# Stick-breaking attention: score and value products of two heads in one TensorE step, and another static schedule

## The edit

The score products of both heads become one step that issues them back to back, and so do the value products, where the two heads alternate for each tile of 128 keys. The element work (`sl`, `sw`) and the transposes (`s2`) stay by head, in streams of their own. The pair step waits for both heads. The scheduler gets a fixed lead for each stream (`ahead`), which is added to the remaining work when it chooses; several step times in its model are altered, and some lanes are shared in another way. The arithmetic is the same.

```diff
@@ -294,7 +294,7 @@
             if at[k] < len(l) and l[at[k]][0] != "need":
                 t = begin(k)
                 if t < math.inf:
-                    heads.append((max(t, free[model(l[at[k]])[1][0][0]]), -left[k][at[k]], len(flight), k))
+                    heads.append((max(t, free[model(l[at[k]])[1][0][0]]), -left[k][at[k]] - ahead[k], len(flight), k))
         if not heads:
             assert all(i == len(l) for i, l in zip(at, lists)), "streams wait for each other"
             return order, {s: (begins[s], ends[s]) for s in begins}
@@ -759,8 +759,8 @@
         def query_steps():
             yield from all_ahead()
             for ht in range(4):
-                for h in range(2 if ht else 0):
-                    yield ("need", ("scored", ht - 1, h))
+                if ht:
+                    yield ("need", ("scored", ht - 1))
                 yield ("back", SB_Q + ht)
                 yield ("back", SB_K + ht)
                 yield ("done", ("queries", ht))
@@ -774,8 +774,7 @@
                 yield ("done", ("values", ht))
                 yield ("back", SB_G + ht)
                 for half in range(2):
-                    for h in range(2):
-                        yield ("need", ("half", ht, half, h))
+                    yield ("need", ("half", ht, half))
                     yield ("sot", ht, half)
                     yield ("done", ("sot", ht, half))
                 yield ("osq", ht)
@@ -783,28 +782,55 @@
                 yield ("onorm", ht)
                 yield ("smix", ht)
 
+        def pair_steps():
+
+            for ht in range(4):
+                for n, item in enumerate(STICK):
+                    if n == 0:
+                        yield ("need", ("queries", ht))
+                    for h in range(2 if n or ht else 0):
+                        yield ("need", ("arg", *((ht, n - 1) if n else (ht - 1, len(STICK) - 1)), h))
+                    yield ("s1", ht, *item)
+                    yield ("done", ("s1", ht, n))
+                    if n:
+                        yield from value_steps(ht, n - 1)
+                yield ("done", ("scored", ht))
+                yield from value_steps(ht, len(STICK) - 1)
+
+        def value_steps(ht, n):
+            if n == 0:
+                yield ("need", ("values", ht))
+            if n == 0 and ht:
+                yield ("need", ("sot", ht - 1, 1))
+            if STICK[n] == (4, 1):
+                yield ("need", ("sot", ht, 0))
+            for h in range(2):
+                yield ("need", ("turned", ht, n, h))
+            yield ("s3", ht, *STICK[n])
+            yield ("done", ("valued", ht, n))
+            if STICK[n] in ((3, 0), (7, 0)):
+                yield ("done", ("half", ht, STICK[n][0] // 4))
+
         def head_steps(h):
 
             for ht in range(4):
-                yield ("need", ("queries", ht))
-                yield ("s1", ht, *STICK[0], h)
                 for n, item in enumerate(STICK):
+                    yield ("need", ("s1", ht, n))
+                    if n >= 2 or ht:
+                        yield ("need", ("turned", *((ht, n - 2) if n >= 2 else (ht - 1, n + len(STICK) - 2)), h))
+                    yield ("sl", ht, *item, h)
                     for part in range(3):
                         yield ("sw", ht, *item, h, part)
-                    if n + 1 < len(STICK):
-                        yield ("s1", ht, *STICK[n + 1], h)
-                    if n + 2 == len(STICK):
-                        yield ("done", ("scored", ht, h))
+                    yield ("done", ("arg", ht, n, h))
+
+        def turn_steps(h):
+            for ht in range(4):
+                for n, item in enumerate(STICK):
+                    yield ("need", ("arg", ht, n, h))
+                    if n or ht:
+                        yield ("need", ("valued", *((ht, n - 1) if n else (ht - 1, len(STICK) - 1))))
                     yield ("s2", ht, *item, h)
-                    if n == 0:
-                        yield ("need", ("values", ht))
-                    if n == 0 and ht:
-                        yield ("need", ("sot", ht - 1, 1))
-                    if item == (4, 1):
-                        yield ("need", ("sot", ht, 0))
-                    yield ("s3", ht, *item, h)
-                    if item in ((3, 0), (7, 0)):
-                        yield ("done", ("half", ht, item[0] // 4, h))
+                    yield ("done", ("turned", ht, n, h))
 
         def modulation_steps():
             for b in range(1, len(MODS)):
@@ -824,7 +850,7 @@
                 return [("w", step[1])], [("ACT", 1.1), ("DVE", 1.2)]
             if kind == "back":
                 ct = step[1]
-                lane = ("raw", SHIFTED.index(ct) % 2) if ct in SHIFTED else "values" if SB_V <= ct < SB_G else ("from", ct)
+                lane = ("raw", SHIFTED.index(ct) % 2) if ct in SHIFTED else "values" if SB_V <= ct < SB_G else ("from", ct - (ct - IN_G) % 4)
                 return [lane], [("SP", 4.0)]
             if kind == "shift":
                 return ["prep", ("raw", SHIFTED.index(step[1]) % 2)], [("DVE", 2.3)]
@@ -836,17 +862,17 @@
                 if kind == "keep":
                     return [], parts + ([("DVE", 0.7)] if ct in range(IN_G, SB_Q) or ct >= SB_G else [])
                 return [("raw", SHIFTED.index(ct) % 2)], parts
-            if kind in ("s1", "sw", "s2", "s3"):
+            if kind in ("s1", "sl", "sw", "s2", "s3"):
                 width = item_shape(*step[2:4])[1] / BANK
-                h = step[4]
+                h = step[4] if kind in ("sl", "sw", "s2") else None
                 item = ("item", h, STICK.index(step[2:4]) % 2)
                 return {
-                    "s1": lambda: ([("z", h), item, ("see", ("from", SB_K + step[1]))],
-                                   [("PE", 0.1 + 0.43 * width), ("ACT", 0.45 + 1.35 * width)]),
+                    "s1": lambda: ([("z", 0), ("z", 1), ("see", ("from", SB_K))], [("PE", 0.1 + 1.07 * width)]),
+                    "sl": lambda: ([("z", h), item], [("ACT", 0.45 + 1.35 * width)]),
                     "sw": lambda: ([("z", h), item], [[("DVE", 0.25 + 0.6 * width)], [("DVE", 0.15 + 1.15 * width)],
                                                       [("DVE", 0.25 + 0.6 * width), ("ACT", 0.15 + 0.45 * width)]][step[5]]),
                     "s2": lambda: ([item, ("turned", h)], [("PE", 0.1 + 0.45 * width), ("DVE" if h else "ACT", 0.15 + 0.45 * width)]),
-                    "s3": lambda: ([("turned", h), ("see", "values")], [("PE", 0.1 + 0.45 * width)]),
+                    "s3": lambda: ([("turned", 0), ("turned", 1), ("see", "values")], [("PE", 0.1 + 0.9 * width)]),
                 }[kind]()
             head = [("head", step[-1])]
             heads = [("head", 0), ("head", 1)]
@@ -866,9 +892,9 @@
                 "ktok": lambda: (["c"], [("PE", 0.5), ("ACT", 0.5)]),
                 "btok": lambda: (["c"], [("PE", 0.5), ("ACT", 0.5)]),
                 "inv": lambda: ((heads if step[3] == 1 else heads + [slot] if step[3] == 0 else [("see", slot)]),
-                                [("PE", 0.9), ("DVE", 3.0 if step[3] == 0 else 1.5)]),
-                "lvl": lambda: (head, [("PE", 0.9), ("ACT", 0.6)]),
-                "lvl2": lambda: (head, [("PE", 1.8), ("DVE", 1.5)]),
+                                [("PE", 1.0), ("DVE", 3.0 if step[3] == 0 else 1.5)]),
+                "lvl": lambda: (head, [("PE", 1.1), ("ACT", 0.6)]),
+                "lvl2": lambda: (head, [("PE", 2.1), ("DVE", 1.5)]),
                 "lvl3": lambda: (head + [slot], [("PE", 0.9), ("DVE", 0.8)]),
                 "c0": lambda: (["c"], [("DVE", 0.1)]),
                 "c1": lambda: (["c", slot], [("PE", 0.5), ("DVE", 0.4)]),
...
@@ -898,8 +924,12 @@
                 return ("in", step[-2]), 1, step[0] != "part" and step[-1] == NB - 1
             return None, 0, False
 
-        by1, at1 = timed([inverse_steps(), chain_steps(), y_steps(), split_steps(), prep_steps(), ahead_steps(), query_steps(),
-                          stick_steps(), head_steps(0), head_steps(1), modulation_steps()], model1, BANKS1, 5, weights1, 4, 4.0)
+        streams1, ahead1 = zip(
+            (inverse_steps(), -270), (chain_steps(), 70), (y_steps(), 200), (split_steps(), 0),
+            (prep_steps(), 200), (ahead_steps(), 0), (query_steps(), 200), (stick_steps(), 0),
+            (pair_steps(), 200), (head_steps(0), -200), (head_steps(1), -200), (turn_steps(0), 0),
+            (turn_steps(1), 140), (modulation_steps(), 50))
+        by1, at1 = timed(streams1, model1, BANKS1, 5, weights1, 4, 4.0, ahead1)
         order1 = list(at1)
         sends1 = sorted((s for s in order1 if s[0] in ("ws", "back", "mod")), key=lambda s: at1[s][0] - (0.0 if s[0] == "back" else 4.0))
         pool1 = sorted((s for s in order1 if s[0] in ("keep", "rmix", "smix") or s[0] == "inv" and s[3] == 0),
@@ -1154,13 +1184,15 @@
                     t.wait_ge(*is_back(SB_V, step[1]))
```

(35 more changed lines are left out.)

## The computation

```python
def stick_breaking_group(p, sb_g):
    q, k, v, g = jnp.split(p, 4, axis=-1)
    ...
    def block(args):                      # one block of 128 queries
        z = jnp.einsum('bhqd,bhkd->bhqk', q_blk, k).astype(jnp.float32) * scale
        mask = k_pos[None, :] < q_pos[:, None]
        log_1m = jnp.where(mask, jax.nn.log_sigmoid(-z), 0.0)
        after = lax.cumsum(log_1m, axis=3, reverse=True) - log_1m
        attn = jnp.where(mask, jnp.exp(jax.nn.log_sigmoid(z) + after), 0.0)
        return jnp.einsum('bhqk,bhkd->bhqd', attn.astype(v.dtype), v)
    ...
```

## Where the time went without the edit

| | before |
|---|---|
| time, median of 3 (lowest to highest) | 3378.64 us (3378.16 to 3384.53) |
| profiled execution: its time, its span | 3381.43 us, 3379.6 us |
| granted TensorE clock, mean | 0.911 |
| TensorE (PE) busy | 2909.2 us, 86% |
| VectorE (DVE) busy | 1769.5 us, 52% |
| ScalarE (ACT) busy | 1109.8 us, 33% |
| chain that ended last: PE, DVE, ACT | 77%, 12%, 5% |

### Profiler output for the unedited kernel

How to read it: one execution, slowest core, us unless ns; L and a number is a source line. 1 busy time by engine, 2 the same in 40 slices (tenths; PEclk the granted TensorE clock), 3 DMA queues, 4 the chain that set the end, 5 groups by cost and what they waited for, 6 DMA issues and landing times.

```text
span 3379.6 us, 38170 instructions
## 1 busy us (share of the span) xinstructions
PE 2909.2 (86%) x15940; PEld 2264.4 (67%) x15940; DVE 1769.5 (52%) x2701; ACT 1109.8 (33%) x1737; POOL 75.6 (2%) x142
## 2 busy tenths in 40 slices
PE   6999988988889988758779788887696899999995
PEld 4788766766667753347668667676444788888884
DVE  2111167676788762333634625536324576676675
ACT  5211223333555541333424325334213122222212
POOL 0000010000000000000000000000000000000000
PEclk9999988988889988879889889898797899999997
DMA  5222231213010013100010010010301111111111
GB/s 214 84 97 100 88 125 63 100 44 104 22 44 1 32 38 156 68 7 32 20 37 26 13 49 20 16 47 14 125 0 44 38 50 56 44 38 57 57 32 50
DMA packets 52155, 190.34 MB, mean 56 GB/s; under 512 B 5777, under 2 KB 6161, under 8 KB 51985
## 3 DMA queue, kind: packets, MB, share of 16 engines
q1 hardware_dynamic: 44640, 161.18, 13.6%
q0 software_dynamic: 7344, 26.74, 1.9%
HBM read 156.96 MB, written 30.93 MB: 56 GB/s over the span
## 4 chain that ended last, share of the span: by engine, by line
PE 77%; DVE 12%; ACT 5%; issue 2%; DMA 1%; SPq 0%; POOL 0%; POOLq 0%; DVEq 0%; ACTq 0%
PE bank L430 75%; PE bank L1171 1%; DVE z L1389 1%; PE bank L2036 1%; DVE w_r L2225 1%; DVE states_hi L2325 1%; DVE X L2195 1%; DMA ow<-w_out 0%; ACT L423 0%; DVE ot L2218 0%; DMA w<-w_ada 0%; DVE z L1380 0%; PE bank L1023 0%; DVE z L1395 0%; DMA ht<-mix_kept 0%
## 5 line engine op out<-in xcount | busy, mean ns | idle before, releaser
L430 PE MATMUL bank<-X_r,wp 128*128 128x512 f32 x1408 | 435.1, 390 | 0.0
L430 PEld LDWEIGHTS bank<-X_r,wp 128*128 128x128 f32 x1408 | 265.5, 189 | 55.5
L430 PE MATMUL bank<-h_low,wh 128*128 128x512 f32 x640 | 262.6, 410 | 23.9 <-DVE w_r L2225 23.9
L430 PE MATMUL bank<-hT_low,wp 128*128 128x512 f32 x704 | 275.5, 391 | 7.0 <-DVE hT_low L2700 7.0
L430 PE MATMUL bank<-h_high_r,w_r 128*128 128x512 f32 x640 | 255.1, 399 | 0.0
L430 PE MATMUL bank<-h_high_r,wh 128*128 128x512 f32 x640 | 254.6, 398 | 0.0
L430 PE MATMUL bank<-wd,fa 128*128 128x512 f32 x1056 | 244.8, 393 | 10.2 <-issue 9.0
L1693 DVE TENSOR_TENSOR prod<-bank,rows 128x512 f32<-128x512 f32 x208 | 142.5, 685 | 181.2 <-PE bank L430 181.2
L430 PEld LDWEIGHTS bank<-wd,fa 128*128 128x128 f32 x1056 | 200.1, 190 | 53.3 <-issue 9.4
L430 PE MATMUL bank<-h_low,w 128*128 128x512 f32 x528 | 209.7, 397 | 2.1 <-DVE w_r L1217 2.1
L430 PE MATMUL bank<-h_high,w 128*128 128x512 f32 x528 | 209.2, 396 | 0.0
(11 more groups left out here) (439 smaller groups left out, 5453.0 us busy)
## 6 DMA issues: line engine op xcount, KB each, us to landing
w<-w_ada SPq DMA_DIRECT2D x60, 512.0 KB, 5.6
w<-w_up SPq DMA_DIRECT2D x44, 512.0 KB, 3.7
w<-w_hg SPq DMA_DIRECT2D x40, 512.0 KB, 3.2
w<-w_in SPq DMA_DIRECT2D x33, 512.0 KB, 3.3
ahead_kept<-ahead POOLq DMA_DIRECT2D x29, 512.0 KB, 3.5
w<-w_down SPq DMA_DIRECT2D x22, 512.0 KB, 3.2
raw<-ahead_kept SPq DMA_DIRECT2D x9, 512.0 KB, 5.6
mixT<-mix_kept SPq DMA_DIRECT2D x8, 512.0 KB, 7.0
```

The source lines that it names most:

```text
L430: return t.e.matmul(o, lhsT, rhs, start=start, stop=stop, skip_group_check=True)
```

## Expected

TensorE was taken as the busiest engine of the mixers stage (720 of 825 us); 35 us saved on scores plus 35 on values made 70, of which 60 to 65%, 45 us, was gain: 3334 us, range 3298 to 3364.

## Timing with the edit

Faster: a run takes 3.2% less time than it did.

The changed kernel takes 3270.22 us (median of 4 runs, 3269.44 to 3271.84), the kernel before beside it 3378.4 us: a ratio of 0.9676, 95% interval 0.9663 to 0.9689. The gain is 108 us, where 45 us were forecast.

A forecast was written before the change was run, and what follows sets the result against it.

The forecast's parts named there:

- the new leads and step times I count as neutral: Mixers stage: the scheduler's new stream leads and altered step times were given no gain or loss in the sum.
- short waits of TensorE: Mixers stage: TensorE's idle time is spread over many short waits, so saved TensorE time shortens the stage, not one for one.
- What is saved on TensorE: Mixers stage: pairing saves about 35 us of 84 on scores, alternating heads about 35 of 81.5 on values; 70 us together.
- What of it reaches the end: Mixers stage: 60 to 65% of the 70 us, 45 us, becomes gain; VectorE limits, pair waits and recurrence holes take the rest.
- The way to the other side: Mixers stage: coupled heads demand VectorE and ScalarE together, the delayed recurrence ends alone, about 3395 us; chance of slower 0.06.

The follow-up runs named there:

- that kernel, with the attention done early: The kernel before with only the change's leads and new inverse step times, score and value products still by head: 3359.23 us, ratio 0.9937.

## Looking back

### Why the prediction was half of the gain

**The main cause is the new order of the steps, not the shorter products.** The forecast was 45 us of gain; the gain is 108 us. A kernel with the split streams, the leads and the step times of the change, but with every score and value product still a step of its own head, took 3307 us against 3381 us before: 74 us. Pairing the products then brings the 37 us to 3270. With the overlap of the pairs fully undone in the order of the change, by products that take in both heads, the kernel took 3292, so of those 37 us about 22 are the overlap on TensorE. The other 15 are what is left over: joined steps and the other order that they give, which no run parts. By the 95% intervals of the ratios the 74 us are uncertain by some 8 us, the 22 by some 7 and the 15 by some 10.

**The step that failed: "the new leads and step times I count as neutral".** The term was put at nothing, and with the split of the streams, for which the prediction has no term at all, it measured 74 us. It was said without a row that bears on it. The rows showed short waits of TensorE spread over the stage, and the prediction took them as given, a share of the stage that would eat part of any saving. They are a property of the order, and the order was what the diff replaced.

**What is saved on TensorE: right in kind, 9 us short in size.** The prediction put scores at 84 us with 35 saved, and values at 81.5 us with 35 saved; measured were 86.2 us with 40 and 81.5 us with 39.5 saved. Two heads on the two halves of the array, rows for the scores and columns for the values, take the time of one: 1.13 us for a pair of scores of 512 keys against 1.12 for a single one, and 1.09 us for a value pair against 1.09. The Trainium skill, page TensorEngine Tiling (Array Packing), section Key Properties, says that different tiles can execute weight loads and matmuls in parallel; this case's trace agrees, with those numbers.

**What of it reaches the end: the share about right, the sum it was taken of not.** The prediction expected 60 to 65% of 70 us, 45 us. The pairing with all that it brings was worth 37 us, the overlap alone, in one order, 22 us. Against the busy times of the two groups of products that is little: 22 of 61.5 us, 36%. But TensorE's busy time over the whole execution grew by only 36 us (2807.6 to 2843.3) when the overlap was undone, and 22 of 36 is 61%; without pairing it was 57 us higher (2864.6), and 37 of 57 is 65%. The busy times of groups that run into each other can't be added up as time of the engine. That the share comes out so near is partly luck, with differences uncertain by 7 us and more, and it does not save the sum, which lacked the 74 us.

**The way to the other side was real.** The prediction priced an order that leaves one body of work alone at the end at 3395 us, but with the recurrence last. Pairing and split streams without leads took 3402 us, and the whole change with only the lead of the inverse at 0 took 3387; in both the attention was last. Which body is last matters: the recurrence alone kept TensorE 96% busy at a clock of 1.00 over 138 us, and that kernel, with the attention done early, was still 22 us faster than before. The attention alone kept it 56% busy at 0.56 over 198 us. The attention has to be spread under the recurrence. That both end together is not enough: in the kernel before the recurrence's last state came at 1251 us and the last value product at 1256, and with unsplit streams and leads found anew, at 3342 us, at 1212 and 1209. In the kernel of 3307 us the attention was done at 1116 and the recurrence at 1180.

**Why the leads are needed.** The scheduler chooses by the remaining work of a stream. By its own figures, worked out while the program is built, a head's stream before had 337 us left at its start, the inverse 572. Splitting the attention into products, element work and transposes, each stream counted from its longest successor, lowers that to 263, so the inverse wins more often and the attention is left over; the new step times raise the inverse to 620. The lead of -270 on the inverse puts this right; in the finished order it is worth 117 us. The lead of the preparation, which moves its first part under the projections, is worth 28 us. These two do not add up with the rest, since each is measured against the finished order.

**Where the 74 us show in the trace.** In that kernel the scores and values still take 156 us of TensorE, 12 less than before, yet the stage is 92 us shorter, of which 14 are paid back beside the projections. TensorE's idle time in it fell from 91 to 54 us, and its busy time by 55 us: 12 in those products, about 7 in preparation that moved beside the projections, and the rest over many groups whose work is the same. The clock is 0.97 in place of 0.90, and one group of 768 instructions of the inverse takes 106.7 us and not 113.6, a mean of 285 ns in place of 302. So this order was paid twice, in idle time and in shorter instructions; no run holds the order and alters the clock, but within the changed kernel the same pair of scores took 2.08 us at a granted clock of 0.50 and 1.13 us at 1.00.

**What stays open.** With unsplit streams and leads found anew the kernel took 3342 us, 35 us more than the kernel with split streams and products by head. How much of the 35 is the splitting is not shown: the two also differ in the shared lanes, in the time of the value step and in the leads, and the search may have missed a better order. How the gain divides among the other leads and the step times was not tried.

### What to carry to other kernels

Where a static order merges several bodies of work, predict the order before the operations: look which body can fill the busiest engine alone and which can't, and see that the second ends no later than the first. Judge cheaper instructions by the busy time of the whole engine, not by that of their own groups: the overlap was worth 61% of the first and 36% of the second, and the same edit with an order that no longer suited it was a loss. When a diff touches priorities or the times that a scheduler works with, give that its own term and a wide range; it isn't neutral because the arithmetic is the same.

### What the runs showed of the hardware

Two value products on the two column halves of the array overlap in full only where they alternate: a pair of 512 keys took 1.09 us with the heads alternating, 1.55 us with four products of one head and then four of the other, and 2.02 us where each product needed the whole array. For score products on the two row halves the pair took 1.13 us, and 1.96 us over the whole array. The level of the clock counts as much as the overlap: in one and the same kernel, the changed one, another such pair of scores took 2.08 us where the granted clock was 0.50 (1.2 GHz), against 1.13 us where it was 1.00:

```profile
1117.76 2.08 PE L430 MATMUL bank<-tile_sk,tile_sq 64*128 64x512 f32 x4
```

The granted clock went with the order of the steps: 0.90 in the stage before at 89% busy, 0.97 without pairing at 92%, 0.95 with pairing at 88%, 1.00 where the recurrence ran alone at 96%, and 0.56 where the attention ran alone at 56%. The busy share of a stage alone does not tell it, as 0.90 at 89% and 0.95 at 88% show.
